# Gates by seven products: a joined high-and-low operand, parts of 256 channels, sums and a final add on GpSimd

### What is the reference?

```python
h = rmsnorm(x, norm_mix_g[i])                 # 512 x 2048
u = h @ w_in[i]                               # ... -> ga, gb: 2048 columns each
c_g, b_g, xa, za, q, fl, iv, og, ga, gb = jnp.split(u, split_idx, axis=-1)
...
m = jax.nn.sigmoid(ga) * (ya @ w_a_out[i]) + jax.nn.sigmoid(gb) * (yb @ w_b_out[i])
x = x + m @ w_o[i]
```

### What was edited?

The high and low activations become the two halves of one tensor (`XHL`, `TXHL`), so that one matmul of 512 columns takes a high weight block against both: high×high lands in the left half of a bank, high×low in the right half. Low×high is added to the right half. The two halves of each result are added at the end, by GpSimd. A bank then holds 128 channels instead of 256, so a group is worked in two parts of four units, 256 channels each, with a unit of 256 rows (and 256 more, 1024 below) by 256 channels. GpSimd makes the weight sums for all but the first three units. A unit's load is four transfers with runs of 512 bytes instead of two with runs of 1024. The seven evictions now come once per part, and `ya` is reloaded during the last four units.

```diff
+        if _name[0] in ("ga", "gb"):
+            UNITS.append((_w, _k % 8 * 128, _c + 256 * (_k // 8)))
+            continue
...
-    XH = sb("XH", [16, 512], F32R, 40960)
-    XL = sb("XL", [16, 512], F32R, 73728)
+    XHL = sb("XHL", [2, 16, 512], F32R, 40960)
+    XH, XL = XHL[:, 0], XHL[:, 1]
...
     def act_dense(name, feed=None, ahead=2):
...
-                    A.wait_ge(dve, (yield dve, ("s4", m)))
+                    by = dve if m - SEVEN[0] < 3 else pool
+                    A.wait_ge(by, (yield by, ("s4", m)))
...
+            if name[0] in ("ga", "gb") and k % 8 == 7:
+                part = (name, k // 8)
+                yield from seven_out_act(part)
+                act_turns.specials.append(seven_gate_act(part))
...
     def dve_dense(name, feed=None, ahead=2):
...
-                    if m - SEVEN[0] > 1 and m + 1 in SEVEN:
-                        yield from weight_sums_dve(m + 1)
...
+            if name[0] in ("ga", "gb") and k % 8 == 7:
+                part = (name, k // 8)
+                yield from seven_out_dve(part)
...
     def load_unit():
...
-            nc.sync.dma_start(raw_blocks(m)[:, 0:4:3], weights[w][row:row + 128, col:col + 512]
-                              .rearrange("p (b c) -> p b c", c=256)).then_inc(s.sem, s.step())
-            nc.sync.dma_start(raw_blocks(m)[:, 1:3], weights[w][row + 1024:row + 1152, col:col + 512]
-                              .rearrange("p (b c) -> p b c", c=256)).then_inc(s.sem, s.step(m))
+            for block, r, c in ((0, row, col), (3, row, col + 128), (1, row + 1024, col), (2, row + 1024, col + 128)):
+                nc.sync.dma_start(raw_blocks(m)[:, block].rearrange("p (q c) -> p q c", q=2),
+                                  weights[w][r:r + 256, c:c + 128].rearrange("(q p) c -> p q c", p=128)
+                                  ).then_inc(s.sem, s.step(*([m] if block == 2 else [])))
...
     def seven_pe(name):
...
-                for j in range(2):
-                    b = bank[mine[i]][:, 256 * j:256 * j + 256]
-                    left_high = WH7[w][:, SLOT[which], 128 * j:128 * j + 128]
-                    left_low = WL7[w][:, SLOT[which], 128 * j:128 * j + 128]
-                    nc.tensor.matmul(b, left_high, right_high, start=u == 0 and j == 0, stop=False, skip_group_check=True)
-                    nc.tensor.matmul(b, left_high, right_low, start=False, stop=False, skip_group_check=True)
-                    ins = nc.tensor.matmul(b, left_low, right_high, start=False, stop=u == 7, skip_group_check=True)
+                whole = bank[mine[i]][:, :].rearrange("p (a t) -> p a t", a=2)
+                for q in range(2):
+                    pair = token_pair(which, 2 * v + q)
+                    left_high = WH7[w][:, SLOT[which], 128 * q:128 * q + 128]
+                    left_low = WL7[w][:, SLOT[which], 128 * q:128 * q + 128]
+                    nc.tensor.matmul(whole, left_high, pair, start=v == 0 and q == 0, stop=False, skip_group_check=True)
+                    ins = nc.tensor.matmul(bank[mine[i]][:, 256:512], left_low, pair[:, 0], start=False,
+                                           stop=v == 3 and q == 1, skip_group_check=True)
...
+    def seven_fold_pool(part):
+        out = out_of(part)
+        G.wait_ge(ev_d, (yield ev_d, (part, PRODUCTS.index("22"))))
+        nc.gpsimd.tensor_tensor(out[:, :, FIRST_HALF], out[:, :, FIRST_HALF], out[:, :, SECOND_HALF], ALU.add
+                                ).then_inc(pool.sem, pool.step(("fold", part)))
...
+    def weight_sums_pool(m):
+        blocks, sums = raw_blocks(m), sums_of(m)
+        G.wait_ge(raw[m % NRAW], (yield raw[m % NRAW], m))
+        G.wait_ge(lo, (yield lo, m - 2))
+        nc.gpsimd.tensor_tensor(sums[:, 0:2], blocks[:, 0:3:2], blocks[:, 3:4].broadcast_to([128, 2, 256]), ALU.add
+                                ).then_inc(pool.sem, pool.step(("s13", m)))
+        G.wait_ge(pool, (yield pool, ("s13", m)))
+        nc.gpsimd.tensor_tensor(sums[:, 2], sums[:, 1], blocks[:, 0], ALU.add).then_inc(pool.sem, pool.step(("s2", m)))
+        G.wait_ge(pool, (yield pool, ("s2", m)))
+        nc.gpsimd.tensor_tensor(sums[:, 3], blocks[:, 1], sums[:, 2], ALU.add).then_inc(pool.sem, pool.step(("s4", m)))
...
     def pool_program():
...
+        parts = [((name, g), h) for name in ("ga", "gb") for g in range(4) for h in range(2)]
+        for m in SEVEN[3:]:
+            yield from weight_sums_pool(m)
+            if (m - SEVEN[0]) % 4 == 2:
+                yield from seven_fold_pool(parts[(m - SEVEN[0]) // 4 - 1])
+        yield from seven_fold_pool(parts[-1])
         yield from ada_pool()
...
         def reload_ya():
+            yield from idle(9)
             for k in range(4):
-                yield from idle(3)
-                Y.wait_ge(dense, (yield dense, ("unit", FIRST["gb", 3] + 2 * k + 1)))
+                Y.wait_ge(dense, (yield dense, ("unit", FIRST["gb", 3] + 4 + k)))
```

More of the change, by code:

```diff
@@ L194 @@
     for _k in range(0, _nk, 2):
-        _row = _r + (_k + 8) % 16 * 128 if _name[0] == "out" else _r + _k * (64 if _name[0] in ("ga", "gb") else 128)
+        if _name[0] in ("ga", "gb"):
+            UNITS.append((_w, _k % 8 * 128, _c + 256 * (_k // 8)))
+            continue
+        _row = _r + (_k + 8) % 16 * 128 if _name[0] == "out" else _r + _k * 128
         UNITS.append((_w, _row, _c))
@@ L271, in build @@
     T2 = sb("T2", [8, 256], F32, W0 + 73728)
-    TXH = sb("TXH", [3, 8, 256], F32R, W0)
-    TXL = sb("TXL", [3, 8, 256], F32R, W0 + 49152)
+    TXHL = sb("TXHL", [2, 12288], F32R, W0)
+    TXH, TXL = (TXHL[:, part, 0:6144].rearrange("p (s u c) -> p s u c", s=3, u=8) for part in range(2))
     OUT7 = [sb(f"OUT7_{u}", [4, 512], F32, W0 + 32768 + 8192 * u) for u in range(2)]
@@ L524, in sp_dense, with token_pair @@
             yield from sp_turns.after_step()
[L526 to L533, removed]
-    def seven_pe(name):
[L536 to L540, removed]
-        for u in range(8):
-            n = FIRST[name] + u
+    def token_pair(which, u):
+        row, half = {"11": (u, FIRST_HALF), "12": (u + 8, FIRST_HALF), "s4": (u + 8, SECOND_HALF),
+                     "s2": (u, SECOND_HALF), "22": (u, None), "s1": (8 + u, None), "s3": (16 + u, None)}[which]
+        return XHL[:, :, row, half] if half else TXHL[:, :, 256 * row:256 * row + 256]
+    def seven_pe(name):
+        for u in range(8):
+            if u % 4 == 0:
+                part = (name, u // 4)
+                mine = take(7, 0, 8)
+                banks[part] = mine
+                gone = [held[b] for b in mine]
+                for i, b in enumerate(mine):
+                    held[b] = (ev_d if i else ev_a, (part, i))
+            n, v = FIRST[name] + u, u % 4
             w = (n - SEVEN[0]) % 3
-            T.wait_ge(xhi, (yield xhi, ("t2", u)))
-            T.wait_ge(xlo, (yield xlo, ("t2", u)))
+            T.wait_ge(xhi, (yield xhi, ("t2", 2 * v + 1)))
+            T.wait_ge(xlo, (yield xlo, ("t2", 2 * v + 1)))
             for i, which in enumerate(PRODUCTS):
-                right_high, right_low = token_block(which, u)
                 made_by = ("plain", n) if SLOT[which] < 3 else n
@@ L550, in seven_pe @@
                 T.wait_ge(lo, (yield lo, made_by))
-                if u == 0 and gone[i]:
+                if v == 0 and gone[i]:
                     T.wait_ge(gone[i][0], (yield gone[i]))
-                for j in range(2):
-                    b = bank[mine[i]][:, 256 * j:256 * j + 256]
-                    left_high = WH7[w][:, SLOT[which], 128 * j:128 * j + 128]
-                    left_low = WL7[w][:, SLOT[which], 128 * j:128 * j + 128]
-                    nc.tensor.matmul(b, left_high, right_high, start=u == 0 and j == 0, stop=False, skip_group_check=True)
-                    nc.tensor.matmul(b, left_high, right_low, start=False, stop=False, skip_group_check=True)
-                    ins = nc.tensor.matmul(b, left_low, right_high, start=False, stop=u == 7, skip_group_check=True)
-                done = [(name, i)] * (u == 7) + [("unit", n)] * (i == 6)
+                whole = bank[mine[i]][:, :].rearrange("p (a t) -> p a t", a=2)
[6 more added lines that the diff above has]
+                                           stop=v == 3 and q == 1, skip_group_check=True)
+                done = [(part, i)] * (v == 3) + [("unit", n)] * (i == 6)
                 if done:
@@ L564, in seven_pe, with gate_index, out_of, seven_out_dve @@
                     yield from pe_turns.after_step()
-    def gate_index(name):
-        return name[1] + 4 * (name[0] == "gb")
-    def quarter(out, half, tokens):
[L570 to L575, removed]
+    def gate_index(part):
+        (name, g), h = part
+        return 2 * (g + 4 * (name == "gb")) + h
+    def out_of(part):
+        return OUT7[gate_index(part) % 2]
+    def quarter(out, half, tokens):
+        return out[:, 2 * half + tokens]
+    def seven_out_dve(part):
+        out = out_of(part)
```

(46 more changed lines are left out.)

### What did one profiled run look like?

One profiled execution on the slowest core, in us unless ns is written; L12 is line 12 of the kernel. 1 busy time (PEld: TensorE's weight loads), 2 busy tenths in 40 slices (PEclk: granted clock), 3 DMA queues, 4 the chain that ended last, 5 costly groups with the idle time before them and its releaser, 6 DMA issues.

```text
span 2485.9 us, 34300 instructions
## 1 busy us (share of the span) xinstructions
PE 2478.2 (100%) x13766; PEld 2111.0 (85%) x13766; DVE 1589.4 (64%) x2611; ACT 975.6 (39%) x1331; POOL 250.9 (10%) x388
## 2 busy tenths in 40 slices
PE   9999999999999999999999999999999999999999
PEld 8888888888889999988888888888888888888888
DVE  7656744457698888777787762585355555665435
ACT  6633325333344444431232353442344344444423
POOL 0002110012100000023234303200000000000001
PEclk9999999999999999999999999999999999999999
DMA  5333333333434343488788633336322334334532
GB/s 193 110 92 95 100 101 100 95 97 97 127 102 153 119 145 122 151 330 284 271 302 285 213 104 100 93 92 189 88 74 77 97 108 109 107 107 117 176 99 102
DMA packets 214141, 343.30 MB, mean 138 GB/s; under 512 B 68128, under 2 KB 87456, under 8 KB 210528
## 3 DMA queue, kind: packets, MB, share of 16 engines
q1 hardware_dynamic: 192256, 277.93, 36.5%
q0 software_dynamic: 20000, 54.38, 6.2%
q10 hardware_dynamic: 1728, 8.81, 0.9%
HBM read 308.01 MB, written 20.97 MB: 132 GB/s over the span
## 4 chain that ended last, share of the span: by engine, by line
PE 99%; DVE 1%; issue 0%; ACT 0%; ACTq 0%; DVEq 0%
PE bank L398 81%; PE bank L559 4%; PE bank L558 4%; PE bank L557 4%; PE bank L1734 1%; PE bank L1732 1%; PE bank L1733 1%; PE bank L1040 0%; PE bank L1099 0%; PE bank L1024 0%; PE bank L1102 0%; PE bank L1067 0%; PE bank L2124 0%; DVE WL L471 0%; PE bank L2232 0%
## 5 line engine op out<-in xcount | busy, mean ns | idle before, releaser
L398 PE MATMUL bank<-XH,WH 128*128 128x512 f32 x2392 | 929.7, 391 | 0.0
L398 PE MATMUL bank<-XH,WL 128*128 128x512 f32 x2392 | 925.1, 389 | 0.8 <-DVE WL L471 0.8
L398 PE MATMUL bank<-XL,WH 128*128 128x512 f32 x2392 | 924.5, 389 | 0.0
L471 DVE TENSOR_TENSOR WL<-RAW,WH 128x1024 fp32r<-128x1024 f32 x366 | 453.4, 1240 | 480.4 <-ACT WH L433 479.4
L433 ACT CAST WH<-RAW 128x1024 fp32r<-128x1024 f32 x366 | 383.3, 1048 | 838.2 <-PE bank L398 819.2
L398 PEld LDWEIGHTS bank<-XH,WL 128*128 128x128 f32 x2392 | 448.9, 188 | 94.3 <-DVE WL L471 1.4
L398 PEld LDWEIGHTS bank<-XH,WH 128*128 128x128 f32 x2392 | 449.4, 188 | 92.5 <-issue 0.2
L398 PEld LDWEIGHTS bank<-XL,WH 128*128 128x128 f32 x2392 | 449.1, 188 | 92.4 <-issue 0.5
L398 PE MATMUL bank<-WH,XL 128*128 128x512 f32 x384 | 149.4, 389 | 0.0
L398 PE MATMUL bank<-WH,XH 128*128 128x512 f32 x384 | 149.4, 389 | 0.0
L398 PE MATMUL bank<-WL,XH 128*128 128x512 f32 x384 | 149.4, 389 | 0.0
(11 more groups left out here) (395 smaller groups left out, 3118.0 us busy)
## 6 DMA issues: line engine op xcount, KB each, us to landing
RAW<-in_w_in SPq DMA_DIRECT2D x239, 512.0 KB, 3.7
RAW<-in_w_in SPq DMA_DIRECT2D x130, 256.0 KB, 3.0
ASX<-in_w_ada POOLq DMA_DIRECT2D x108, 256.0 KB, 5.5
AST<-in_w_ada POOLq DMA_DIRECT2D x84, 256.0 KB, 5.9
RAW<-in_w_o SPq DMA_DIRECT2D x32, 512.0 KB, 4.8
RAW<-in_w_gate SPq DMA_DIRECT2D x32, 512.0 KB, 3.8
RAW<-in_w_out SPq DMA_DIRECT2D x32, 512.0 KB, 3.8
gates_dram<-OUT ACTq DMA_DIRECT2D x8, 1024.0 KB, 4.5
```

Of the source, the lines that this page charges most:

```text
L398: ins = nc.tensor.matmul(bank[b][:, cols], l, r[:, cols], start=first, stop=final)
L471: nc.vector.tensor_tensor(low_of(m), RAW[:, m % NRAW], high_of(m).bitcast(F32), ALU.subtract).then_inc(lo.sem, lo.step(m))
```

### How fast was the old version?

| | |
|---|---|
| time, median of 3 runs | 2488.18 us (2487.38 to 2488.26) |
| the profiled execution's own time | 2487.72 us |
| its span | 2485.9 us |
| TensorE (PE) busy | 2478.2 us, 100% |
| weight loads (PEld) busy | 2111.0 us, 85% |
| VectorE (DVE) busy | 1589.4 us, 64% |
| ScalarE (ACT) busy | 975.6 us, 39% |
| GpSimd (POOL) busy | 250.9 us, 10% |
| chain that ended last | PE 99%, DVE 1% |
| granted TensorE clock | full in all 40 slices |

### What happened to the run time?

Change in run time: +1.9%.

The changed kernel takes 2534.58 us (median of 4 runs, 2534.19 to 2537.5) against 2488.22 us: 1.0188 times as long, 95% interval 1.0176 to 1.0200, or 46.4 us more.

The account below looks back on a forecast made before the run. The prediction took TensorE to bound the gates, with everything else staying below 4.85 us a unit. From 2488.2 us it took 12 us for shorter matmuls and added 1 us of hand-over waits: 2477 us, range 2473 to 2492.

Parts of the forecast that it names:

- GpSimd needs 4.1 us a unit: In the gates, GpSimd's sums (3.3 us) and final add (0.8 us) keep it 85% busy, below TensorE's 4.85 us a unit.
- Shorter matmul time: In the gates, joining two 256-column matmuls into one of 512 saves 13.4 ns, 896 times: 12 us off the path.
- triple: In the gates, three 256-column matmuls taking 360 ns; with two joined into one of 512 columns, 346.6 ns.
- The way to the other side: GpSimd at its slowest row limits the gates at 6.2 us a unit: 2559 us, halfway about 2495; any slowdown 0.15.
- Loads in runs of 512 bytes: In the gates, 1024 packets a unit at 68 ns each need 4.4 us on sixteen engines, below 4.85 us.
- The hand-over to the next stage: Where the gates end, about 1 us of waits, since the operand's reload is squeezed into the last four units.

### Why was the prediction wrong?

The prediction was 2477 us, 12 us faster for the matmuls and 1 us back; measured were 2534.6.

**The main cause.** GpSimd, which makes the sums of weight blocks and the final add of each part (half a group's channels, four units of weights), became the limit of the gates, because its adds and VectorE's subtractions hold each other up. A part took 22.9 us where TensorE needs about 19.4. With VectorE reading the same elements through one SBUF input instead of two (by a reduction in place of the subtraction, so that the low weight parts are not made), and GpSimd's work and its order kept, the kernel took 2483.6 us: 51.0 us less, more than the whole loss. GpSimd's adds of 256 elements at the second step of the sums fell from a median of 1603 to 743 ns.

**The step that failed: GpSimd needs 4.1 us a unit and "just fits".** The sum took the medians of GpSimd's adds elsewhere in the kernel and VectorE's times from before, as if the engines were independent. (By proportion, 1024 elements a unit come to 2 × 1.55 = 3.1 us and not to the 3.3 of the sum; this changes little.) Measured were 22.9 − 3.0 = 19.9 us of work a part, 5.0 us a unit, and with a wait of 3.0 us a part a period of 5.7 us. The adds alone don't need it: at their undisturbed lengths they come to 4 × (1.30 + 0.74 + 0.74) + 2.41 = 13.5 us a part, 3.4 us a unit. What was missing in the sum are VectorE's subtractions, 4 × (0.96 + 1.23) = 8.8 us a part; if none of it could overlap, both together would need 22.3 us (an estimate). That is somewhat too high, as with only the final add moved a part took 20.6 us, and that it lies near the measured 22.9 is in part chance, since the wait of 3.0 us is in the latter. Either way it is above TensorE's 19.4. The trace of the kernel before held the hint: equal adds of 512 elements took from 1285 to 2373 ns.

**What the prediction left out: the order of GpSimd's program.** The final add of a part stands ahead of the next sums and waits for VectorE's last eviction; the evictions stand behind a subtraction that needs GpSimd's newest sum. GpSimd lost 3.0 us a part there. With the final add one unit later the kernel took 2499.5 us, 35.1 us less. Part of this is that some sums then ran beside evictions and were not stretched (GpSimd's adds took 283.3 instead of 298.6 us in all). So the place of the final add decides most of the loss as long as the adds are stretched, but it is not the root: with the add moved the kernel is still 11.5 us above the old one, and with the adds unstretched and the add in its place TensorE waits 0.3 us in all the gates. The two gains (35.1 and 51.0 us) are not to be added: each alone nearly brings a part down to what TensorE needs.

**Shorter matmul time: right in kind, its size 6 to 11 us instead of 12.** Joining high×high and high×low was to cut a triple from 360 to 346.6 ns. With one-input reads on VectorE what is left of a triple, a pair, took 347 ns, and the gates 311.5 instead of 322.5 us. With GpSimd's work left out it took 353 ns, and the gates 316.5 us. The 346.6 ns of the forecast is thus one of two fixed paces of the same matmuls at full granted clock, and which one a kernel gets the prediction could not know: with one-input reads the pairs took 353 ns until TensorE's only wait in the gates, and 346.7 from there on. What sets the pace is open.

**The way to the other side was named and had the right engine.** GpSimd at its slowest row was to give 6.2 us a unit and 2559 us. It came to 5.7 us a unit; but the prediction gave it a small chance instead of asking what makes that row slow.

**Loads in runs of 512 bytes: right.** A bound of 4.4 us a unit was to fit. It was far too high: a packet took 29 ns in the changed kernel (34.7% of 16 engines over 300 us for 57080 packets) instead of the 68 of the sum, so a unit needs about 1.9 us. With no work on GpSimd, TensorE waited for nothing in the gates.

**The hand-over to the next stage: 1 us forecast, 4.8 us measured.** That stage went from 87.1 to 91.9 us; with GpSimd's work left out it still took 90.0 us, 2.9 more than before. In the changed kernel TensorE waited 3.3 us there, 1.9 for an eviction of the last part and 1.4 for low weight parts of the new stage, against 0.4 us before; the profile puts none of it on the reload that the forecast named.

**Taking the sums back does not mend it.** With the weight sums back on VectorE and only the final add on GpSimd the kernel took 2505.9 us, VectorE busy for 318.85 of 334 us in the gates: one add of VectorE a part stood behind the final add for 2.07 us, and a part took 21.1 us.

### What carries over to other kernels?

Before work moves from VectorE to GpSimd, add up GpSimd's adds and those VectorE instructions that read two operands from SBUF as if one engine did both; evictions with an operand in PSUM may be left out. Here that gave 22.3 us a part, where 20.6 to 22.9 were measured. If the sum is above the pace of the bounding engine, the move doesn't free what it seems to. And an in-order engine near its limit shouldn't have an instruction that waits for the end of a stage ahead of work that the next stage needs.

### What did the runs show of the hardware?

In these traces a blocked instruction shows as a long one, not as idle time: VectorE's subtraction of 1024 elements took 1.23 us alone and up to 3.43 us behind a final add on GpSimd. The Trainium skill, SBUF — State Buffer, section "Who interferes with whom", says that a VectorE instruction with at most one SBUF input, outside its faster two-port modes, does not contend with GpSimd. The traces agree: beside a reduction with one input GpSimd's adds of 512, 256 and 256 elements kept 1299, 743 and 739 ns, and in the changed kernel adds of 256 beside an eviction, whose other operand is in PSUM, took 724 to 729.

The same alternation of a matmul over 512 columns and one over 256 ran at 353 ns or at 346.7 ns a pair, both at full granted clock, each with its own cycle of start times that repeats to within a nanosecond. In these kernels the pace changed only where TensorE had waited.

Short pauses of TensorE went with a lower clock. In the changed kernel it paused for 1.57 and 1.09 us between 784 and 789 us; from 789 to 793 us the granted clock was 0.57, and a pair took 640 ns. Its pauses at the start of a part were up to 1.9 us, the mean granted clock of the gates was 0.96 (a mix of full speed, 2.4 GHz, and 1.2), and it was busy for 332.92 us; with the final add one unit later its pauses there were 1.1 us at most, the clock 1.00, and the same matmuls took 319.83 us of busy time. How much of those 13 us lay on the path was not tried.
